# Padded mLSTM scores, five weight buffers, a tap on ScalarE, and a new order in the gate sums and in HGRN

## The chip, the cores and the metric

The kernel runs on one core of a Trainium2 chip. The metric is the device time of one execution in microseconds (us), the median of several runs. TensorE, VectorE, ScalarE and GpSimd appear as PE, DVE, ACT and POOL; SP issues most of the transfers.

## The reference, cut

A sequence of 256 rows of width 1024 passes through two layers, and then through a third block of attention branches and a feed-forward network. Each of the two layers adds a mixer and a feed-forward part, both shifted, scaled and gated by rows that a product with `ada_w` gives:

```
for layer in range(2):
    mod = cond @ ada_w[layer] + ada_b[layer]          # shift1, scale1, gate1, shift2, scale2, gate2
    hn = rmsnorm(x, norm1_w) * (1 + scale1) + shift1
    y = mlstm_mixer(hn) if layer == 0 else hgrn2_mixer(hn)
    x = x + gate1 * y
    hn = rmsnorm(x, norm2_w) * (1 + scale2) + shift2
    y = swiglu(hn) if layer == 0 else moe_swiglu(hn)  # 8 experts, two per row
    x = x + gate2 * y
```

The change is in the two mixers. mLSTM projects its input with `m_w_in`; the columns of queries and keys go through a causal convolution of four taps and SiLU; eight heads form the products of queries and keys, weigh them with decays that come from gate rows and their running maximum, multiply by the values, and are normalized per head; then follows a product with `m_w_out`. HGRN2 forms `f = lb + (1 - lb) * sigmoid(.)` and `k = (1 - lb) * sigmoid(-.)`, takes the logarithm of `f` and its running sums, and multiplies queries and keys with decays.

## The kernel before, in words

The kernel is one program with an order written out by hand for every engine; engines wait for each other on semaphores. All weights are fp32 and are streamed, most in pieces of 1 MB. SP issues each piece (`load`, L498) into the next slot of a ring, `raw`, once the slot is free: for weights of products that is when VectorE has made the low half, for ada weights when VectorE has accumulated the piece. ScalarE makes the high half of a piece (`hi`, L681, `whi<-raw`), VectorE the low half as the difference (`lo`, L2384, `wlo<-raw,whi`), and TensorE takes three matmuls for each product (`three`, L1440 to L1442). The ada weights aren't multiplied on TensorE at first: VectorE multiplies them with the condition and accumulates (L2397, L2399, L2410 to L2413), and TensorE sums the rows at the end (`ada_rows`, L1582; `sum_rows`, L1570).

The mLSTM stage lies from 38 to 178 us. `M_BEFORE` (L132) and `M_SLOTS` (L133) are strings in which a `w` stands for a weight piece and an `a` for an ada piece: the first for the pieces ahead of the heads, the second for the pieces in each of the slots of the heads. SP, ScalarE and VectorE all follow them. The ring has three slots here. TensorE computes the columns of queries and keys (two units each), the gate product (L1831) between them, and the values. VectorE makes the gate rows (L2817 to L2828) with ScalarE's tanh, exponential and logarithm between, and convolves each group q of four banks in `convolve`: the first tap multiplies out of PSUM (L2841), the other three accumulate (L2844). ScalarE applies SiLU. In slot h of the heads TensorE runs `m_scores(h)` (L1857 to L1862: a row product that spreads the running maximum, a product of keys and queries, a causal mask), half a unit of the output gate's product, and `m_values(h - 1)` (L1871 to L1873). Between scores and values stand ScalarE's exponential and VectorE's `m_weights` (L2867), and VectorE divides (L2876 to L2880). A head's queries and keys are 64 rows of the array; the row product has 8 rows. Behind the last scores TensorE sums gate rows (L1582), runs the last values, four filler matmuls (L1545, `keep_busy`), the transposes of the normalized first half (`normed_half(0)`, L1926), six fillers, the two half units of the output projection, and `normed_half(1)`.

The HGRN stage lies from 378 to 540 us. For each half c of the features ScalarE takes two sigmoids (L1150, L1151), scales them to `f` and `k` (L1156, L1161; four operations of 128x256 each) and takes the query's SiLU (L1166). VectorE takes running sums of decays (`decays`, L2993, L2996), and updates the operands level by level (`level_update`, L3006, L3022, L3023) with masks between (`level_mask`, L3038). TensorE runs a level product (L1996) as soon as its operands are there, between the weight units. Operations `h_lo(n)` make the low halves of the weights.

In the experts the rows are dealt to experts. `expert` is the general path, `two_experts` (L1716 in it) the one for the case in which few rows fall to one expert.

## Time and profile before

| | |
|---|---|
| median of 3 runs | 1446.04 us (1446.02 to 1446.37) |
| the profiled execution | 1446.88 us |
| its span | 1445.0 us |
| PE busy | 1402.5 us (97%) |
| DVE busy | 1134.4 us (79%) |
| ACT busy | 784.3 us (54%) |
| POOL busy | 4.4 us |
| read from HBM | 343.66 MB, 239 GB/s |

The span is from the first to the last instruction that the profile shows; 1.88 us of the execution lie around it. Busy times are sums over the whole span, and stages differ, so the windows by stage and the rows of single waits say more than the table. In a row of the time line the first number is the start, the second the length, and a bracket at the end says how long the engine was idle before it and what ended that.

### The profile page before, as it was taken

Reading aid. Unit: us, or ns where it says so; the run is one execution under the profiler, and the core shown is the slowest. Engines: PE = TensorE matmul, PEld = TensorE weight load, DVE = VectorE, ACT = ScalarE, POOL = GpSimd, SP = SyncE. Lnnn points to the kernel's source line nnn. Section 1 sums busy time; section 2 is a strip of 40 time slices with the busy share of each in tenths; the row PEclk is TensorE's granted clock in tenths of the full one; section 3 lists DMA queues with packets and bytes.
Section 4 is the critical chain, followed back from the end, with each engine's and each line's share of the span. In section 5 each row is a group of like instructions: output and inputs, shape, how many; then the busy total and the mean of one; then the engine's idle time right before and its main releaser. Section 6 shows DMA issues by size and latency. Waiting matters only on the chain.

```text
span 1445.0 us, 20755 instructions
## 1 busy us (share of the span) xinstructions
PE 1402.5 (97%) x8152; PEld 1184.1 (82%) x8152; DVE 1134.4 (79%) x1282; ACT 784.3 (54%) x855; POOL 4.4 (0%) x8
## 2 busy tenths in 40 slices
PE   5999999999989999999999999999999999999999
PEld 4877799899887877888888788787887787888887
DVE  3788798887877778988988988988886677666564
ACT  1535443334473656777777678675665443454442
POOL 0000000000000000000000000000000000000000
PEclk9999999999999999999999999999999999999999
DMA  9768679998463465999999999965554335355653
GB/s 356 252 251 278 228 262 337 313 304 298 142 220 117 169 213 160 366 334 310 355 345 306 344 351 339 335 248 171 179 175 146 117 117 175 117 175 192 202 167 109
DMA packets 200465, 345.84 MB, mean 239 GB/s; under 512 B 10593, under 2 KB 89025, under 8 KB 196289
## 3 DMA queue, kind: packets, MB, share of 16 engines
q1 hardware_dynamic: 193392, 338.71, 68.5%
q10 hardware_dynamic: 6992, 6.02, 1.4%
q8 instruction: 55, 0.90, 0.3%
q14 instruction: 26, 0.21, 0.0%
HBM read 343.66 MB, written 1.05 MB: 239 GB/s over the span
## 4 chain that ended last, share of the span: by engine, by line
PE 77%; DVE 11%; issue 4%; ACT 3%; DMA 3%; SPq 1%; DVEq 0%; ACTq 0%
PE ps L1440 20%; PE ps L1442 19%; PE ps L1441 19%; PE ps L1508 5%; DVE wlo L2384 4%; PE ps L1510 3%; ACT whi L681 2%; DMA raw<-in_m_w_in 2%; PE ps L1545 1%; PE ps L1996 1%; DMA Z<-in_ada_w 1%; PE ps L2240 1%; DVE Z L2844 1%; PE ps L2280 1%; PE ps L1486 1%
## 5 line engine op out<-in xcount | busy, mean ns | idle before, releaser
L2384 DVE TENSOR_TENSOR wlo<-raw,whi 128x2048 fp32r<-128x2048 f32 (+2 forms) x201 | 438.8, 2194 | 96.5 <-ACT whi L681 89.6
L681 ACT ACTIVATE whi<-raw 128x2048 fp32r<-128x2048 f32 (+2 forms) x201 | 369.1, 1838 | 255.3 <-PE ps L1442 198.7
L1440 PE MATMUL ps<-whi,AHL 128*128 128x512 f32 (+1 forms) x816 | 322.2, 395 | 7.3 <-DVE wlo L2384 3.8
L1441 PE MATMUL ps<-wlo,AHL 128*128 128x512 f32 (+1 forms) x816 | 312.9, 384 | 0.0
L1442 PE MATMUL ps<-whi,AHL 128*128 128x512 f32 (+1 forms) x816 | 312.8, 383 | 0.0
L1440 PEld LDWEIGHTS ps<-whi,AHL 128*128 128x128 f32 x816 | 154.2, 189 | 46.4 <-DVE wlo L2384 11.1
L1442 PEld LDWEIGHTS ps<-whi,AHL 128*128 128x128 f32 x816 | 154.1, 189 | 28.3
L1441 PEld LDWEIGHTS ps<-wlo,AHL 128*128 128x128 f32 x816 | 154.4, 189 | 24.9
L1440 PE MATMUL ps<-whi,HH 128*128 128x512 f32 x432 | 171.6, 397 | 1.1 <-DVE HL L3419 0.6
L1442 PE MATMUL ps<-whi,HL 128*128 128x512 f32 x432 | 168.4, 390 | 0.0
L1441 PE MATMUL ps<-wlo,HH 128*128 128x512 f32 x432 | 168.4, 390 | 0.0
L1440 PE MATMUL ps<-AHL,whi 128*128 128x256 f32 x480 | 137.9, 287 | 2.7 <-DVE wlo L2384 2.7
L1441 PE MATMUL ps<-AHL,whi 128*128 128x256 f32 x480 | 136.5, 284 | 0.0
L1442 PE MATMUL ps<-AHL,wlo 128*128 128x256 f32 x480 | 136.4, 284 | 0.0
L2384 DVE TENSOR_TENSOR wlo<-acc,whi 128x2048 fp32r<-128x2048 f32 (+1 forms) x48 | 101.0, 2112 | 19.0 <-ACT whi L681 18.1
L1508 PE MATMUL ps<-AHL,whi 128*128 128x512 f32 x320 | 113.2, 399 | 0.0
L681 ACT ACTIVATE whi<-acc 128x2048 fp32r<-128x2048 f32 (+1 forms) x48 | 85.1, 1774 | 35.6 <-PE ps L1442 35.6
L1440 PEld LDWEIGHTS ps<-whi,HH 128*128 128x128 f32 x432 | 81.1, 188 | 21.7 <-DVE wlo L2384 2.4
L681 ACT ACTIVATE whi<-Z 128x2048 fp32r<-128x2048 f32 (+2 forms) x43 | 73.9, 1719 | 45.1 <-PE ps L1442 39.2
L1440 PEld LDWEIGHTS ps<-AHL,whi 128*128 128x128 f32 x480 | 92.7, 193 | 5.0 <-issue 4.1
L1442 PEld LDWEIGHTS ps<-whi,HL 128*128 128x128 f32 x432 | 81.1, 188 | 17.3
L1441 PEld LDWEIGHTS ps<-wlo,HH 128*128 128x128 f32 x432 | 81.2, 188 | 16.2 <-issue 0.2
(400 smaller groups left out, 1910.0 us busy)
## 6 DMA issues: line engine op xcount, KB each, us to landing
raw<-in_ada_w SPq DMA_DIRECT2D x31, 1024.0 KB, 6.2
raw<-in_w_in SPq DMA_DIRECT2D x26, 1024.0 KB, 5.1
raw<-in_moe_w_up SPq DMA_DIRECT2D x24, 1024.0 KB, 7.3
raw<-in_h_w_in SPq DMA_DIRECT2D x16, 1024.0 KB, 5.5
raw<-in_moe_w_gate SPq DMA_DIRECT2D x16, 1024.0 KB, 7.3
raw<-in_moe_w_down SPq DMA_DIRECT2D x16, 1024.0 KB, 6.0
acc<-in_moe_w_down SPq DMA_DIRECT2D x16, 1024.0 KB, 7.7
Z<-in_ada_w SPq DMA_DIRECT2D x14, 1024.0 KB, 7.1
```

Of the source, the lines that this page charges most:

```text
L681: act.activation(whi[:, h, 0:n], w.at[s][:, 0:n], ACT.Copy).then_inc(w_hi, 1)
L1440: pe.matmul(o, sh, mh, start=first, stop=False)
L1441: pe.matmul(o, sh, ml, start=False, stop=False)
L1442: return pe.matmul(o, sl, mh, start=False, stop=last)
L1486: pe.matmul(o, wh[:, k, cut], AH[:, k, :], start=n == 0 and (apart or f == 0), stop=False, skip_group_check=True)
L1508: ins = pe.matmul(ps[:, bank + f, :], wh[:, k, cut], AHL[:, k, :, :].rearrange("p a t -> p (a t)"), start=k == 0, stop=False)
L1510: ins = pe.matmul(ps[:, bank + f, 0:SEQ], wl[:, k, cut], AH[:, k, :], start=False, stop=k == KT - 1)
L1545: pe.matmul(ps[:, bank, 0:SEQ], ident, ones[:, :], start=True, stop=True)
L1996: ins = pe.matmul(o, k, q, start=True, stop=True)
L2240: ins = pe.matmul(ps[:, t_bank_s(gh), c0:c0 + width], q[:, 128 * i:128 * (i + 1)], k[:, 0:width], start=True, stop=not causal)
L2280: ins = pe.matmul(ps[ro:ro + dh, t_bank_o(OUT_OF[gh]), c0:256], v[:, i, dh * h:dh * (h + 1)], pts[:, gh % 2, 256:512 - q0] if i else pts[: ...
L2384: dve.tensor_tensor(wlo[:, h, 0:n], w.at[s][:, 0:n], whi[:, h, 0:n].bitcast(fp), ALU.subtract)\
```

## The change

- **Five buffers.** In the mLSTM stage the ring of weight pieces has five slots (`N_RAW_M`): the three of `raw`, `acc[:, 0, :]`, and eight of the twelve rows of `LF`, which is a plain name for the memory of `HL`. In the FFN behind it two of the additional slots no longer wait for the mixer's end.
- **Padded scores.** All operands have 128 rows. Queries are taken as they lie (two heads in 128 rows); the keys of each head go to a buffer `head_keys` that GpSimd has set to zero, with the head's 64 rows written by ScalarE's SiLU (two operations on 64 rows in place of one). The running maximum is kept as a high and a low part in rows 0 to 7 and 32 to 39 of `high_rows`, and `picks` holds ones for both. VectorE gets a copy of `picks`, a zeroing of `high_rows`, and a subtraction.
- **The first tap on ScalarE.** `first_tap(q)`, four operations of 128x256 out of PSUM; `convolve(q)` on VectorE waits for it and does three taps. One low half more stands ahead of the first convolution.
- **Behind the heads.** `ada_rows` comes after the last values; the four fillers are gone; `normed_half(1)` stands between the two half units of the output projection.
- **HGRN.** The scaling of half 0 moves from ScalarE to VectorE (`forget_scale`, behind `h_lo(4)`); the order of `h_lo`, `level_update`, `level_mask` and `decays` on VectorE is new; on ScalarE `level_out(0, 8)` stands ahead of `value_out(0)`.
- **Experts.** Ten fillers for each tile group in the general path.

```
+N_RAW_M = 5
-                self.slot, self.depth, self.uses = 0, N_RAW, [0] * N_RAW_E
-                self.at = raw_at
+                self.slot, self.depth, self.uses = 0, N_RAW_M, [0] * N_RAW_E
+                self.at = raw_mlstm
...
+            w.free_at[N_RAW] = (ada_used, 3)
...
-            for slot in range(N_RAW, N_RAW_E):
-                w.free_at[slot] = (ts_ready, 4)
+            w.free_at[N_RAW_M] = (ts_ready, 4)
...
+            pool.memset(head_keys, 0.0).then_inc(keys_clear, 1)
...
+            def first_tap(q):
+                act.wait_ge(w_used, 2 * q + 2)
+                for k in range(4):
+                    ins = act.activation(qk[:, kk, :], ps[...], ACT.Identity, bias=..., scale=...)
+                ins.then_inc(conv_first, 1)
...
             act.activation(rows[:, 3, :], rows[:, 3, :], ACT.Ln, bias=1.0).then_inc(g_act, 1)
+            first_tap(0)
             take(M_BEFORE[6:7])
...
             take(M_BEFORE[7:9])
+            first_tap(1)
...
+                    for x in range(2):
+                        half = slice(64 * x, 64 * x + 64)
+                        ins = act.activation(head_keys...[half, :, x, :], qk[half, 4:8, :], ACT.Silu)
...
+                if c == 0:
+                    return
                 act.wait_ge(u_free, 2 * c + 1)
...
+            level_out(0, 8)
             value_out(0)
-            level_out(0, 8)
...
+                keep_busy(w, 10)
                 put_back(pair(w), 1)
...
-                q, k = qk[ro:ro + 64, kt, :], qk[ro:ro + 64, 4 + kt, :]
+                pick = picks[:, h:h + 1].to_broadcast([128, 128])
+                q, k = qk[:, h // 2, :], head_keys[:, h, :]
...
-                if slot == M_HEADS - 1:
-                    p, _ = w.next_pair()
-                    pe.wait_ge(ps_free, p)
-                    pe.wait_ge(ada_used, 16)
-                    ada_rows(6, acc[:, 1, :], 0).then_inc(ada_sum, 1)
                 if slot >= 1:
                     m_values(slot - 1)
+            p, _ = w.next_pair()
+            pe.wait_ge(ps_free, p)
+            pe.wait_ge(ada_used, 16)
+            ada_rows(6, acc[:, 1, :], 0).then_inc(ada_sum, 1)
...
-            keep_busy(w, 4, spare_bank)
...
-            m_unit(w, second_bank, 0, 4, KT)
             pe.wait_ge(ts_ready, 2 * stage[0])
             normed_half(1)
+            m_unit(w, second_bank, 0, 4, KT)
...
+            link(dve.tensor_copy(high_rows[0:8, :], rows[:, 6, :]))
+            dve.tensor_tensor(high_rows[32:40, :], rows[:, 6, :], high_rows[0:8, :].bitcast(fp), ALU.subtract)
...
+            def forget_scale():
+                dve.wait_ge(u_free, 1)
+                for k in range(4):
+                    ins = dve.tensor_scalar(flatA[:, one], flatA[:, one], lbc[...], lbc[...], ALU.mult, ALU.add)
+                both(ins, f_set, 1)
+                for k in range(4):
+                    ins = dve.tensor_scalar(hk[:, one], hk[:, one], lbc[...], None, ALU.mult)
+                ins.then_inc(forget_scaled, 1)
```

SP's loads at the start of the mLSTM stage; each row is a piece, and the name ahead of the arrow is the slot. Before:

```order
L498 DMA raw<-in_m_w_in 128x8x256
L498 DMA raw<-in_ada_w 128x2048 x2
L498 DMA raw<-in_m_w_in 128x8x256 x2
L498 DMA raw<-in_m_w_in 128x4x512 x4
L498 DMA raw<-in_ada_w 128x2048
```

The same place in the changed kernel:

```order
L506 DMA acc<-in_m_w_in 128x8x256
L506 DMA LF<-in_ada_w 128x2048
L506 DMA raw<-in_ada_w 128x2048
L506 DMA raw<-in_m_w_in 128x8x256 x2
L506 DMA acc<-in_m_w_in 128x4x512
L506 DMA LF<-in_m_w_in 128x4x512
L506 DMA raw<-in_m_w_in 128x4x512 x2
L506 DMA raw<-in_ada_w 128x2048
```

The pieces and their order are the same; two of five now go to `acc` and `LF`, so a slot comes round again after five pieces and not after three.

VectorE at the two convolutions (the rows 128x255, 254 and 253 are the taps 1 to 3). Before:

```order
L2384 TENSOR_TENSOR wlo<-raw,whi 128x2048
L2841 TENSOR_SCALAR Z<-ps,vec 128x256 x4
L2844 SCALAR_TENSOR_TENSOR Z<-ps,vec,Z 128x255 x4
L2844 SCALAR_TENSOR_TENSOR Z<-ps,vec,Z 128x254 x4
L2844 SCALAR_TENSOR_TENSOR Z<-ps,vec,Z 128x253 x4
L2384 TENSOR_TENSOR wlo<-raw,whi 128x2048 x2
```

In the changed kernel:

```order
L2413 TENSOR_TENSOR wlo<-acc,whi 128x2048
L2413 TENSOR_TENSOR wlo<-LF,whi 128x2048
L2873 SCALAR_TENSOR_TENSOR Z<-ps,vec,Z 128x255 x4
L2873 SCALAR_TENSOR_TENSOR Z<-ps,vec,Z 128x254 x4
L2873 SCALAR_TENSOR_TENSOR Z<-ps,vec,Z 128x253 x4
L2413 TENSOR_TENSOR wlo<-raw,whi 128x2048
```

The first tap is gone from VectorE, and one low half stands ahead of the first convolution in place of behind it.

VectorE in HGRN, from the end of the running sums to the masks of half 0 (`acc<-acc,AF 128x1024` is `level_update(0, 1)`). Before:

```order
L2996 TENSOR_TENSOR acc<-acc 128x16
L2384 TENSOR_TENSOR wlo<-raw,whi 128x2048
L3006 TENSOR_TENSOR acc<-acc,AF 128x1024
L3038 COPY_PREDICATED Z<-cst,ps 64x8x64 x2
L3022 TENSOR_TENSOR acc<-acc,AF 128x512
L3023 TENSOR_TENSOR acc<-acc,AF 128x512
```

In the changed kernel:

```order
L3037 TENSOR_TENSOR acc<-acc 128x16
L3047 TENSOR_TENSOR acc<-acc,AF 128x1024
L3079 COPY_PREDICATED Z<-cst,ps 64x8x64 x2
L3063 TENSOR_TENSOR acc<-acc,AF 128x512
L3064 TENSOR_TENSOR acc<-acc,AF 128x512
L2413 TENSOR_TENSOR wlo<-raw,whi 128x2048
```

`h_lo(6)` moved from ahead of the first two updates to behind them.

## Rows read from the trace of the kernel before

**Rows 1.** Windows by stage: length, each engine's busy time, granted clock, DMA share, GB/s

```profile
38.00:178.00 140.00, 134.03 (x687) 106.57 (x686) 112.97 (x163) 64.48 (x101) 0.24 (x1) 0.96 0.72 250
378.00:540.00 162.00, 155.34 (x1314) 134.52 (x1314) 126.40 (x161) 89.56 (x135) 3.63 (x2) 1.00 0.54 179
```

**Rows 2.** Time line of PE behind the gate product: start, length, idle before

```profile
56.44 0.35 PE L1440 MATMUL ps<-AHL,whi 128*128 128x256 f32 x1 [2.41 <-DVE wlo L2384]
```

**Rows 3.** Windows around the two dips of the clock (clock third from the end)

```profile
58.00:60.00 2.00, 2.00 (x11) 2.00 (x11) 1.76 (x1) 1.97 (x4) 0.00 (x0) 0.50 0.94 350
62.00:114.00 52.00, 51.62 (x261) 40.65 (x260) 44.71 (x52) 22.54 (x24) 0.00 (x0) 1.00 0.68 248
114.00:122.00 8.00, 7.26 (x23) 5.68 (x22) 7.69 (x16) 2.90 (x4) 0.00 (x0) 0.57 0.79 257
```

**Rows 4.** The chain of waits, ahead of the heads: start, length, what

```profile
86.89 2.36 DVE acc L2399
89.26 6.52 DMA raw<-in_m_w_in
```

**Rows 5.** Windows of the heads on VectorE (third busy time)

```profile
84.68:143.66 58.98, 58.24 (x252) 42.20 (x251) 50.44 (x62) 26.68 (x47) 0.00 (x0) 0.94 0.81 286
120.25:143.66 23.41, 23.41 (x106) 16.49 (x106) 21.84 (x36) 13.09 (x29) 0.00 (x0) 0.97 0.79 269
```

**Rows 6.** Time line of DVE: first split, first tap, and a split in the heads

```profile
54.00 2.29 DVE L2384 TENSOR_TENSOR wlo<-raw,whi 128x2048 fp32r<-128x2048 f32 x1 [5.70 <-ACT whi L681]
...
66.06 1.90 DVE L2841 TENSOR_SCALAR Z<-ps,vec 128x256 f32<-128x256 f32 x4
...
97.76 2.29 DVE L2384 TENSOR_TENSOR wlo<-raw,whi 128x2048 fp32r<-128x2048 f32 x1 [3.45 <-ACT whi L681]
```

**Rows 7.** Time line of ACT: four scaled copies from PSUM in another stage

```profile
381.42 1.93 ACT L735 ACTIVATE AF<-ps,mod,col 128x256 f32<-128x256 f32 x4
```

**Rows 8.** Time line of PE from the last scores on (two records to an fp32 matmul)

```profile
139.66 0.69 PE L1857 MATMUL ps<-Z,cst 8*128 8x256 f32 x2
...
141.97 1.94 PE L1582 MATMUL ps<-acc,ones 128*128 128x512 f32 x4
...
147.71 2.75 PE L1545 MATMUL ps<-ones,cst 128*128 128x256 f32 x12
150.97 0.47 PE L1440 MATMUL ps<-whi,AHL 128*128 128x512 f32 x1 [0.51 <-DVEq L2484]
...
165.62 0.50 PE L1440 MATMUL ps<-whi,AHL 128*128 128x512 f32 x1 [1.63 <-DVE AHL L2475]
```

**Rows 9.** Time line of PE in HGRN: the level products that waited

```profile
413.64 1.15 PE L1996 MATMUL ps<-acc 128*64 128x64 f32 x32 [1.66 <-ACT acc L1166]
...
419.99 1.15 PE L1996 MATMUL ps<-acc 128*64 128x64 f32 x32 [2.13 <-DVE acc L3006]
...
441.75 0.94 PE L1996 MATMUL ps<-acc 128*64 128x64 f32 x25 [0.97 <-DVE acc L3023]
...
460.45 1.15 PE L1996 MATMUL ps<-acc 128*64 128x64 f32 x32 [1.60 <-ACT Z L1186]
```

**Rows 10.** Time lines of ACT and DVE: the forget scaling, and operations near it

```profile
405.69 2.08 ACT L1156 ACTIVATE AF<-AF,col 128x256 f32<-128x256 f32 x4
407.67 1.69 ACT L1161 ACTIVATE acc<-acc,col 128x256 f32<-128x256 f32 x4
...
411.20 2.29 DVE L2384 TENSOR_TENSOR wlo<-raw,whi 128x2048 fp32r<-128x2048 f32 x1 [4.21 <-ACT whi L681]
...
377.40 1.92 DVE L2463 TENSOR_SCALAR TS<-X,col 128x512 f32<-128x512 f32 x4
```

**Rows 11.** Time line of DVE: split 10 of HGRN

```profile
447.65 2.29 DVE L2384 TENSOR_TENSOR wlo<-raw,whi 128x2048 fp32r<-128x2048 f32 x1
```

**Rows 12.** Time line of PE in the experts: the two-expert path

```profile
554.87 0.33 PE L1716 MATMUL ps<-cst,z_back 128*128 128x128 f32 x1 [2.09 <-DVEq L3319]
```

**Rows 13.** Window up to the start of the mLSTM stage

```profile
0.00:38.00 38.00, 21.80 (x308) 16.79 (x309) 13.48 (x32) 8.66 (x12) 0.52 (x5) 0.96 1.00 360
```

More of the change, by code:

```diff
@@ L270, in build @@
         z_back = sb("z_back", [128, 5120], fr)
+        HH = sb("HH", [128, 12, SEQ], fr)
+        HL = sb("HL", [128, 12, SEQ], fr)
         ident = cst[:, C_ID:C_ID + 128]
@@ L462, in after_groups @@
                 w = Walk()
-                w.slot, w.hl, w.pb, w.ada, w.depth = self.slot, self.hl, self.pb, self.ada, self.depth
+                w.slot, w.hl, w.pb, w.ada, w.depth, w.at = self.slot, self.hl, self.pb, self.ada, self.depth, raw_at
                 w.uses = [c + n * (18 // self.depth) for c in self.uses]
@@ L1014, in _ @@
             take(M_BEFORE[7:9])
+            first_tap(1)
             for q in range(2):
                 act.wait_ge(conv_done, q + 1)
-                act.activation(qk[:, 4 * q:4 * q + 4, :], qk[:, 4 * q:4 * q + 4, :], ACT.Silu).then_inc(qk_silu, 1)
+                if q == 0:
+                    act.activation(qk[:, 0:4, :], qk[:, 0:4, :], ACT.Silu).then_inc(qk_silu, 1)
+                else:
+                    act.wait_ge(keys_clear, 1)
+                    for x in range(2):
+                        half = slice(64 * x, 64 * x + 64)
+                        ins = act.activation(head_keys.rearrange("p (k two) t -> p k two t", two=2)[half, :, x, :],
+                                             qk[half, 4:8, :], ACT.Silu)
+                    ins.then_inc(qk_silu, 1)
                 take(M_BEFORE[9 + 2 * q:11 + 2 * q])
@@ L1981, in level_product @@
                     pe.wait_ge(u_free, 2 + 2 * c)
+                    if c == 0:
+                        pe.wait_ge(forget_scaled, 1)
                 else:
@@ L2826, in _ @@
             link(dve.tensor_tensor_scan(rows[:, 6, :], ones[0:8, :], rows[:, 5, :], 0.0, ALU.mult, ALU.max))
-            dve.tensor_copy(high_row, rows[:, 6, :])
+            link(dve.tensor_copy(high_rows[0:8, :], rows[:, 6, :]))
+            dve.tensor_tensor(high_rows[32:40, :], rows[:, 6, :], high_rows[0:8, :].bitcast(fp), ALU.subtract)
             dve.tensor_tensor(rows[:, 7, :], rows[:, 2, :], rows[:, 6, :], ALU.add).then_inc(g_vec, 1)
-            take(M_BEFORE[6:7])
+            take(M_BEFORE[6:8])
             def convolve(q):
-                dve.wait_ge(w_used, 2 * q + 2)
+                dve.wait_ge(conv_first, q + 1)
                 bank = bank_of(w)
-                for tap in range(CONV_K):
+                assert bank == 2 * ((FEATURE_PAIRS[0] + 3 + q) % 4)
+                for tap in range(1, CONV_K):
                     for k in range(4):
@@ L2839, in convolve @@
                         wc = vec[:, V_CONVW + 8 * (CONV_K - 1 - tap) + kk:V_CONVW + 8 * (CONV_K - 1 - tap) + kk + 1]
-                        if tap == 0:
-                            ins = dve.tensor_scalar(qk[:, kk, :], x_, wc, vec[:, V_CONVB + kk:V_CONVB + kk + 1],
-                                                    ALU.mult, ALU.add)
-                        else:
-                            ins = dve.scalar_tensor_tensor(qk[:, kk, tap:], x_, wc, qk[:, kk, tap:], ALU.mult, ALU.add)
+                        ins = dve.scalar_tensor_tensor(qk[:, kk, tap:], x_, wc, qk[:, kk, tap:], ALU.mult, ALU.add)
                     if tap < CONV_K - 1:
@@ L2850, in _ @@
             convolve(0)
-            take(M_BEFORE[7:9])
+            take(M_BEFORE[8:9])
             convolve(1)
```

49 lines of the change are left out of this document (31 added, 18 removed).

## The prediction

> **What bounds the kernel now.** I read the windows by stage first. In the mLSTM stage (38 to 178 us) TensorE is busy 134.03 of 140.00 us at a mean granted clock of 0.96 of full speed, in the HGRN stage (378 to 540) 155.34 of 162.00 at 1.00 [rows 1]. TensorE is thus the bound there, and a change can win in three ways: by filling its gaps (6.0 and 6.7 us), by removing stretches at the lower clock, and by taking work off it. Then I looked for what makes the gaps. Up to 56.44 TensorE waits 2.41 us for the low half of a split weight (`wlo`) [rows 2]; behind that gap the granted clock is 0.50, which is 1.2 of its 2.4 GHz, and after 62 it is 1.00 again, until a mean of 0.57 from 114 to 122 [rows 3]. These waits lead to VectorE, and the chain of waits says why VectorE is late: its accumulation of an ada weight frees a buffer, the transfer into that buffer lasts 6.52 us, ScalarE splits the weight, and only then can VectorE go on [rows 4]. With three buffers a load isn't issued until it is nearly wanted. From its last split before the heads (84.68) to the last head's weights (143.66) VectorE is busy 50.44 of 58.98 us [rows 5]: 8.54 us idle, mostly in such waits (3.45 in one [rows 6]).
>
> **Five buffers and the tap, up to the last head.** I followed VectorE's new order against its old times. Its first split of the stage no longer waits for a transfer issued late (5.70 us idle ahead of it [rows 6]), so TensorE goes from the gate product (which ends at 56.44 - 2.41 = 54.03 [rows 2]) straight into its next unit: no gap, and no half clock behind it, about 4.1 us earlier in all. VectorE gets less out of it, since its gate rows still wait for the gate product; I get -1.9 at its first convolution. Up to the split of 84.68 it also loses the two first taps, 1.90 us each [rows 6]. ScalarE takes them over for about 1.93 per group, the price of four scaled and shifted copies of the same shape [rows 7]; it is busy 64.48 of 140.00 us [rows 1], so it has room, but a split of its own now stands behind the tap and makes VectorE wait some 1.3 us once. So -1.9 - 3.8 + 1.3 = -4.4: that split comes at 80.3. (The padded rows add four small operations on VectorE, about 0.4, inside the 1.9.) From there to 143.66 nothing is removed from VectorE but waits: of the 8.54 us idle [rows 5] I let 0.85 stand (short waits of the last heads, issue) and take off 7.7. The last head's weights start at 143.66 - 4.4 - 7.7 = **131.6**.
>
> **Padded scores.** A slot of TensorE in the last heads is (143.66 - 120.25) / 4 = 5.85 us [rows 5], of which the six score matmuls take 141.97 - 139.66 = 2.31 [rows 8]. A full-row fp32 matmul of 128x256 takes 2.75 / 6 = 0.46 [rows 8], where one over 8 rows takes 0.69. So the two key products (256 and 128 columns) cost some 0.7 in the new form; the two row products, now in the short type, and the two masks I put between 0.2 and 0.5. That is 0.9 to 1.2 in all, a slot of 4.5 to 4.7, and 9 to 11 us less of TensorE over eight heads. I count **none of it as time**: VectorE's work of those four slots is 21.84 us [rows 5], 5.5 a slot, and the change leaves it alone. TensorE alone would be through its last scores by 139.66 - 4.1 - 8 x 1.2 = 126, and before that still without the cold stretch at 114; VectorE's 131.6 is later, so it decides, and TensorE waits some 0.7 to 1.0 us a slot. The price of that idling is the clock: I expect 1.2 GHz in the last heads. The Trainium skill, "TensorE: Matmul & The Clock Gate", "Why this matters for your kernels", says that a matmul contracting over 32 rows takes the same time as one over 128; the rows above differ (0.69 against 0.46). By the rule the padding itself would save nothing, a slot would be some 0.4 us longer, TensorE would idle less, and the rival of the full clock below would have more than its chance.
>
> **Behind the last head.** Old: gate sums (1.94) and values, four fillers, the normalization's transposes, and the output projection starts at 150.97 [rows 8]. New: from 132.2 the last values (about 1.3 at half clock), then the gate sums, 3.5 at half clock, up to 136.9. They cover the work of ScalarE and VectorE between the last head's weights and the normalized features of half 0 (some 2 us). Then the transposes (1.0) to 138.0, and from their end the same chain of ScalarE and VectorE as before (147.71 to 150.97, with the fillers in its shadow [rows 8]): 3.3 us, so **141.3**, or -9.7. With the clock back early it is 140.2, with the clock late 142. The transposes of the second half now stand ahead of the second half unit, which hides their latency: of the wait of 1.63 at 165.62 [rows 8] I take 1.35 off. mLSTM: -9.7 - 1.35 = **-11.0**, between -10 and -12.1.
>
> **HGRN.** Four waits of TensorE add up: 1.66 + 2.13 + 0.97 + 1.60 = 6.36 us [rows 9]. The first two come of ScalarE's chain: sigmoids, 2.08 + 1.69 = 3.77 us of forget scaling, then a split and the query's activation [rows 10]. Moved to VectorE, the scaling stands where VectorE was idle for 4.21 us waiting for that split [rows 10]. Its price there isn't shown: eight operations of 128x256. Four of 128x512 take 1.92 [rows 10], so eight of half the size take between 1.92 (going by elements) and 3.84 (by instructions); I take 2.8, in the middle. That fits into the 4.21, and ScalarE's split ends 3.8 earlier, so the first gap goes, and the second shrinks to about 0.2, as `level_update(0, 1)` no longer stands behind a split. The third goes since the updates 6 and 7 now stand ahead of the second half's decays, the fourth since the output of level 8, which TensorE waits for, comes before the copy of the values on ScalarE. One wait is new: `level_mask(1, 0)` stands behind split 10, which was done by 449.9 [rows 11]; level product (1,1) starts about 1.3 us late. So -6.36 + 0.2 + 1.3 = **-4.9**; with 3.84 for the scaling -3.5; without the new wait -6.4.
>
> **Edits at nothing.** The fillers in the general expert path aren't run: a matmul of the two-expert path stands in the trace [rows 12], and none of the general path's lines does. The memset of the padded keys is on GpSimd, which has nothing else to do at the start; the second key activation waits for it, but only some 75 us later. SP issues the same loads in the same order, and waits less. The fillers dropped behind the heads stood in a wait for VectorE; what they did for the clock is in the half-clock prices above.
>
> **Sum.** 1446.88 (the profiled execution) - 11.0 - 4.9 = 1431.0; the median is 0.84 below that execution, so **1430.1**. In what follows (FFN, experts, attention) nothing is changed.
>
> **Rivals.** *The early loads starve others.* Up to 38 us the DMA engines are full, at 360 GB/s [rows 13]. ScalarE's transfers of gate weights and constants are issued then, and two loads of 1 MB that used to come later now stand beside them: 2.1 MB, 6 us, which VectorE can bear: its casts of the constants are the last it does before it falls idle at 54.00 - 5.70 = 48.3 [rows 6], so they have those 5.7 us to spare. Four loads (4.2 MB) are 12 us: the casts late by 6 more, the split of 54.00 four us late, and the half clock (1.7) kept: 1430.1 + 5.7 = **1435.8**. The Trainium skill, "DMA: Bandwidth & Descriptors", "Issuing engines are not separate DMA queues", says that the transfers of all issuing engines share the same 16 engines and interleave; no row here shows how much a transfer of ScalarE loses to one of SP. *HGRN gives less*: scaling at 3.84, -3.5 in place of -4.9: **1431.5**, and 1433 if the new wait is twice as long. *Full clock in the heads*: gate sums at 1.9 rather than 3.5 and no new wait in HGRN: 1430.1 - 1.6 - 1.3 = **1427.2**. *The buffers don't do it*: the waits are for bandwidth and not for a free buffer. Then the 7.7 shrinks to 2 or so, and the time is about **1436**; against it, the transfer in the chain starts 0.01 us after the accumulation that frees its buffer [rows 4]. *Slower*: TensorE idles a little in every slot, its clock falls in the heads and stays at 1.2 GHz behind them, where TensorE has no gaps. Each us there then brings half a us of work, so 32 us of it eat the 15.9, and 38 make the kernel slower by 0.2%: say **1449**. Against it: behind the gap at 56.44 and in the dip from 114 to 122 the clock was back within 8 us of steady work [rows 3].
>
> **How the numbers follow.** Chances: forecast 0.56 (1427.5 to 1433 by the bounds of its terms), less in HGRN 0.13 (to 1433), full clock 0.10 (down to 1425), starved transfers 0.08, buffers no help 0.09, slower 0.04. Eight in ten: 1426 to 1437. Some 0.2% (2.9 us) is what a measurement of this kernel can tell from no change: faster by more than that 0.95, within it 0.02 (the mild ends of the last two), slower by more 0.03.
>
> **What would show it.** In the trace after: no gap and no half clock at 54 to 62; VectorE nearly without idle time from 80 us on, the last head's weights at about 131.6; TensorE waiting for VectorE in the later slots, at a low granted clock; the output projection from about 141.3; in HGRN no wait of TensorE over 0.5 us but one of about 1.3. I am wrong if VectorE still waits for splits in the heads (buffers), if its casts of the constants come after 50 us (starving), or if the clock is low past 150.

## The result, and the profile after

The changed kernel takes 1437.8 us (median of 5 runs, 1435.0 to 1438.33) where the kernel before takes 1446.04 (5 runs, 1445.71 to 1446.37): a ratio of 0.9944, with an interval of 0.9932 to 0.9955. That is 8.2 us, some half of the 15.9 that were forecast, and 0.8 us above the upper end of the range. A second set of six runs gave 1435.41 against 1444.83, 0.9931 (0.992 to 0.9943).

The profiled execution of the changed kernel took 1435.0 us. The page's head:

```profile
span 1433.2 us, 20730 instructions
...
PE 1392.9 (97%) x8128; PEld 1177.2 (82%) x8128; DVE 1133.1 (79%) x1285; ACT 786.0 (55%) x856; POOL 6.7 (0%) x9
```

Where the 11.8 us between the two spans lie is read from TensorE's time line, at three rows that stand in both programs: the fillers ahead of the FFN (end of the mLSTM stage), the transposes at the start of HGRN, and the router's first product (end of HGRN). Before:

```profile
177.10 4.91 PE L1545 MATMUL ps<-ones,cst 128*128 128x256 f32 x22
378.45 2.01 PE L1556 MATMUL ps<-cst,TS 128*128 128x128 f32 x16 [0.29 <-DVE TS L2463]
548.57 2.17 PE L2143 MATMUL ps<-z_back,t_high 128*128 128x256 f32 x16 [0.31 <-DVE z_back L3258]
```

After, with the rows that answer to [rows 8, 9] between them:

```profile
131.06 0.77 PE L1901 MATMUL ps<-Z 128*128 128x129 f32 x2 [4.52 <-DVE Z L2896]
132.49 2.70 PE L1615 MATMUL ps<-acc,ones 128*128 128x512 f32 x4
138.95 0.47 PE L1473 MATMUL ps<-whi,AHL 128*128 128x512 f32 x1 [0.29 <-DVEq L2513]
163.43 4.91 PE L1578 MATMUL ps<-ones,cst 128*128 128x256 f32 x22
366.48 2.00 PE L1589 MATMUL ps<-cst,TS 128*128 128x128 f32 x16 [0.28 <-DVE TS L2492]
439.10 1.15 PE L2025 MATMUL ps<-acc 128*64 128x64 f32 x32 [1.18 <-DVE Z L3079]
531.76 2.18 PE L2172 MATMUL ps<-z_back,t_high 128*128 128x256 f32 x16 [0.32 <-DVE z_back L3300]
```

| stretch | before | after | difference | forecast |
|---|---|---|---|---|
| up to the end of mLSTM | 177.10 | 163.43 | -13.67 | -11.0 |
| FFN (to the start of HGRN) | 201.35 | 203.05 | +1.70 | 0 |
| HGRN | 170.12 | 165.28 | -4.84 | -4.9 |
| router, experts, attention (to the span's end) | 896.43 | 901.44 | +5.01 | 0 |

Both stages that the change edits give about what was forecast or more. What is missing was lost where TensorE runs the same instructions as before: 6.7 us in the FFN and behind HGRN. Three windows, the first of them ahead of the heads, show the rest as forecast: no half clock at 54 to 62, then TensorE idle and its clock (third from the end) down in one window of the last heads:

```profile
54.00:62.00 8.00, 8.00 (x69) 8.00 (x68) 6.58 (x9) 7.94 (x11) 0.00 (x0) 1.00 1.06 399
126.00:134.00 8.00, 3.48 (x13) 2.47 (x13) 7.55 (x21) 1.71 (x9) 0.00 (x0) 0.58 0.76 264
134.00:142.00 8.00, 7.71 (x36) 5.85 (x35) 5.62 (x14) 3.19 (x14) 0.00 (x0) 0.99 0.00 1
```

VectorE, with the rows that answer to [rows 5, 6, 10]: a low half behind the first tap, the stretch from the last split before the heads to the last head's weights (third busy time), these weights, and the forget scaling.

```profile
64.36 2.29 DVE L2413 TENSOR_TENSOR wlo<-LF,whi 128x2048 fp32r<-128x2048 f32 x1 [1.24 <-ACT whi L690]
79.22:130.36 51.14, 43.08 (x235) 36.44 (x233) 49.92 (x62) 29.43 (x53) 0.00 (x0) 0.97 0.89 330
130.36 0.56 DVE L2896 SCALAR_TENSOR_TENSOR Z<-ps,Z 128x384 f32<-128x384 f32 x1
395.10 1.38 DVE L3024 TENSOR_SCALAR AF<-AF,col 128x256 f32<-128x256 f32 x4
396.51 1.15 DVE L3028 TENSOR_SCALAR acc<-acc,col 128x256 f32<-128x256 f32 x4
```

To find the loss I grouped TensorE's matmuls by line and shape (count, then busy time and mean ns of one). Of the large groups three differ, the products whose operands are the high and low half of the FFN's and experts' activations, `HH` and `HL`. Before:

```profile
L1440 PE MATMUL ps<-whi,HH 128*128 128x512 f32 x432 | 171.6, 397 | 1.1 <-DVE HL L3419 0.6 <-DVE wlo L2384 0.5
L1442 PE MATMUL ps<-whi,HL 128*128 128x512 f32 x432 | 168.4, 390 | 0.0
L1441 PE MATMUL ps<-wlo,HH 128*128 128x512 f32 x432 | 168.4, 390 | 0.0
```

After:

```profile
L1473 PE MATMUL ps<-whi,HH 128*128 128x512 f32 x432 | 173.4, 401 | 0.9 <-DVE HL L3461 0.5 <-DVE wlo L2413 0.4
L1474 PE MATMUL ps<-wlo,HH 128*128 128x512 f32 x432 | 170.6, 395 | 0.0
L1475 PE MATMUL ps<-whi,HL 128*128 128x512 f32 x432 | 170.6, 395 | 0.0
```

They sum to 508.4 us before and 514.6 after, 6.2 more. (The same shape with `AHL` in place of `HH` is 269.8 before and 269.2 after.) A record overlaps the next, so the price of one is read from start to start. In one FFN product, before, ten matmuls lie between these two rows, 2.26 / 10 = 0.226 us each:

```profile
276.28 0.39 PE L1441 MATMUL ps<-wlo,HH 128*128 128x512 f32 x1
...
278.54 0.39 PE L1442 MATMUL ps<-whi,HL 128*128 128x512 f32 x1
```

After, nine lie between these, 2.10 / 9 = 0.233, with TensorE just as busy and at the same granted clock (busy 29.40 of 29.40 us at 1.00 around both places):

```profile
263.62 0.39 PE L1475 MATMUL ps<-whi,HL 128*128 128x512 f32 x1
...
265.72 0.40 PE L1475 MATMUL ps<-whi,HL 128*128 128x512 f32 x1
```

Over the five longest stretches without a break (131 to 143 matmuls) it is 0.2268 to 0.2278 before and 0.2332 to 0.2342 after. What differs is an address. The change needs plain names (`HF`, `LF`) for the memory of `HH` and `HL`, and for that it moves the two lines that allocate these to the end of the list. The lines of the diff that stand ahead of the prediction don't show this edit:

```
         AH, AL = AHL[:, :, 0, :], AHL[:, :, 1, :]
-        HH = sb("HH", [128, 12, SEQ], fr)
-        HL = sb("HL", [128, 12, SEQ], fr)
         acc = sb("acc", [128, 3, UNIT])
...
+            HF = plain.enter_context(nc.sbuf_tensor("HF", [128, 12, SEQ], fp))
+            LF = plain.enter_context(nc.sbuf_tensor("LF", [128, 12, SEQ], fp))
...
         z_back = sb("z_back", [128, 5120], fr)
+        HH = sb("HH", [128, 12, SEQ], fr)
+        HL = sb("HL", [128, 12, SEQ], fr)
```

No memory is new: `head_keys` is a part of `HF`. By the list, `HH` and `HL` move from byte 98688 and 110976 of a partition to 204224 and 216512. Counted from multiples of 256 bytes, they lay at 128 and now lie at 192; the weight halves (`whi` at 24960, `wlo` at 49536) and `AHL` (82304) are at 128 in both, and the buffers in between move by a multiple of 256. The experiments go on from there. In what follows, the place of a buffer is its first byte modulo 256.

### The profile page after: what moved, and what is told of

Same layout as the page of the kernel before. It is cut to its first block, busy times and chain, and to the rows that moved or that the text cites. A ratio compares the mean times of both kernels' runs of the same rounds, so it can differ in the third digit from the quotient of the medians.

```text
span 1433.2 us, 20730 instructions
## 1 busy us (share of the span) xinstructions
PE 1392.9 (97%) x8128; PEld 1177.2 (82%) x8128; DVE 1133.1 (79%) x1285; ACT 786.0 (55%) x856; POOL 6.7 (0%) x9
## 4 chain that ended last, share of the span: by engine, by line
PE 79%; DVE 12%; issue 4%; ACT 3%; DMA 2%; ACTq 0%; DVEq 0%
PE ps L1473 20%; PE ps L1475 19%; PE ps L1474 19%; PE ps L1541 5%; DVE wlo L2413 5%; PE ps L1543 3%; ACT whi L690 2%; DMA raw<-in_m_w_in 1%; PE ps L2025 1%; PE ps L1578 1%; PE ps L2269 1%; PE ps L1519 1%; PE ps L1528 1%; PE ps L1521 1%; PE ps L1589 1%
## 5 line engine op out<-in xcount | busy, mean ns | idle before, releaser
L2413 DVE TENSOR_TENSOR wlo<-raw,whi 128x2048 fp32r<-128x2048 f32 (+2 forms) x194 | 422.8, 2190 | 79.0 <-ACT whi L690 72.2
L690 ACT ACTIVATE whi<-raw 128x2048 fp32r<-128x2048 f32 (+2 forms) x194 | 355.9, 1835 | 233.0 <-PE ps L1475 193.9
L2413 DVE TENSOR_TENSOR wlo<-acc,whi 128x2048 fp32r<-128x2048 f32 (+1 forms) x53 | 112.4, 2128 | 22.9 <-ACT whi L690 21.5
L690 ACT ACTIVATE whi<-acc 128x2048 fp32r<-128x2048 f32 (+1 forms) x53 | 94.7, 1787 | 39.7 <-PE ps L1475 36.6
L2413 DVE TENSOR_TENSOR wlo<-Z,whi 128x2048 fp32r<-128x2048 f32 (+2 forms) x43 | 87.7, 2039 | 8.8 <-ACT whi L690 7.0
```

The source lines that it names most:

```text
L690: act.activation(whi[:, h, 0:n], w.at[s][:, 0:n], ACT.Copy).then_inc(w_hi, 1)
L2413: dve.tensor_tensor(wlo[:, h, 0:n], w.at[s][:, 0:n], whi[:, h, 0:n].bitcast(fp), ALU.subtract)\
```

## The experiments

All kernels compute the full result. A price in us that is taken from two ratios is their difference times 1446; that of the changed kernel against its first and its second set is 0.9944 and 0.9931. A stage's end is the start of the fillers ahead of the FFN.

**The changed kernel once more**, for the scatter.

> The changed kernel once more, for a second profile and more times. The profiled execution of the changed kernel took 1435.0 us, its other four 1437.5 to 1438.3. Theory A: the clock falls in the waits of the last heads (0.58 from 126 to 134 us) and how long it stays low differs from one execution to the next; then this profile, if it lies near 1438, shows more of a low clock between 110 and 150 us than the first one, and the rest of the two traces agrees within 0.5 us. Theory B: the spread is elsewhere (start, experts, attention); then the mLSTM stage ends at the same time in both profiles (the fillers ahead of the FFN's start at 163.4).

1435.41 us, as told above. In its profiled execution the mLSTM stage ended at 164.98 and not at 163.43. The clock explains most of it: behind the same idle stretch it came back later. (The two spans differ by 2.6 us; 1.1 of that lies behind HGRN and isn't explained.)

```profile
126.00:134.00 8.00, 3.72 (x14) 2.96 (x15) 7.55 (x21) 1.71 (x9) 0.00 (x0) 0.53 0.83 295
134.00:142.00 8.00, 7.71 (x31) 5.16 (x30) 4.82 (x13) 3.06 (x12) 0.00 (x0) 0.83 0.02 5
```

The gate sums took 3.62 us there, 2.70 in the first. In eight profiles of kernels that leave this stage alone (those of the changed kernel among them) its end lies between 163.43 and 166.11 (mean 164.9); a single profile can't price an edit here to better than some 2 us.

**Another place for `HH` and `HL` in the changed kernel.**

```
+            plain.enter_context(nc.sbuf_tensor("gap", [128, 16], fp))     # ahead of HF
+        sb("gap2", [128, 16])                                             # ahead of HH
```

> The changed kernel with 64 unused bytes ahead of HH and HL, so that both start at a multiple of 128 bytes, as in the kernel before (address 204288 rather than 204224); nothing else moves. In the profiled execution of the changed kernel every stretch of products with HH and HL as stationary operand ran at 0.234 us per matmul against 0.228 before, 5 to 5.5 us over the kernel. Theory A: the start at an odd multiple of 64 bytes costs this; then those stretches return to 0.227 to 0.228 and the time is some 5.4 us lower than the changed kernel's (about 1432.4 for a median of 1437.8). Theory B: it is the new region of memory, next to Z and the high end, whatever the alignment; then 0.234 stays and the time too.

1433.24 us, 0.992 (0.9907 to 0.9934), by the ratio 1.6 us below the second set, with intervals that overlap. The products are nearly as slow as in the changed kernel, 0.2323 to 0.2333 from start to start:

```profile
L1477 PE MATMUL ps<-whi,HL 128*128 128x512 f32 x432 | 170.6, 395 | 0.0
```

`HH` is now at place 0, a whole multiple of 512 bytes, and it didn't help: that `HH` has to stand on a multiple of some power of two fell.

**The new place in the kernel before.**

```
+        sb("gap", [128, 16])      # ahead of HH
+        sb("gap2", [128, 16])     # behind HL
```

> The kernel before, with HH and HL moved up by 64 bytes and the buffers behind them by 128, so that these two alone start at an odd multiple of 64 bytes (98752 rather than 98688). Theory A (alignment): the stretches with HH and HL go from 0.228 to 0.234 us per matmul and the time rises by about 5.4 us, to 1451.4. Theory B (the region of memory): nothing changes, 1446.0.

1451.16 us, 1.0044 (1.0031 to 1.0057): a shift of `HH` and `HL` by 64 bytes (of the buffers behind them by 128), with no instruction changed, cost the kernel before 6.4 us, and the group rows are those of the changed kernel; the same shape with `AHL` stays at 269.7 us. So the address is the cause, and not the change's buffers, loads or order.

```profile
L1444 PE MATMUL ps<-whi,HL 128*128 128x512 f32 x432 | 170.7, 395 | 0.0
```

This execution shows something more. Its mLSTM stage is that of the kernel before, instruction for instruction, and yet neither of the two dips of [rows 3] is there (two windows below), VectorE's first split starts at 50.83 and not at 54.00 [rows 6], and the stage ends at 173.82 and not at 177.10.

```profile
58.00:62.00 4.00, 4.00 (x36) 4.00 (x35) 3.85 (x7) 3.97 (x4) 0.00 (x0) 1.00 0.71 250
...
114.00:122.00 8.00, 8.00 (x39) 6.02 (x38) 7.79 (x12) 4.15 (x12) 0.00 (x0) 1.00 0.83 267
```

**`HH` and `HL` at place 128**, in two ways: `cond` and `crowded` allocated behind `HL` (`HH` at 204160), and the same with a gap of 256 bytes ahead (204416).

```
-        cond = sb("cond", [128, KT])
-        crowded = sb("crowded", [128, 1], i32)
...                                                     # behind HL:
+        cond = sb("cond", [128, KT])
+        crowded = sb("crowded", [128, 1], i32)
```

> The changed kernel with two small buffers moved from ahead of HH and HL to behind them, so that HH, HL and the other large buffers start 64 bytes lower: at 384 beyond a multiple of 1024, the same as the split weights and as HH and HL in the kernel before (204160; the changed kernel has 448 beyond, 204224, and e_align had 512). Theory A2: a product runs slower when stationary and moving operand start at different places within such a stretch, so that here the products with HH and HL return from 0.234 to 0.228 us per matmul: some 5.3 us less than the changed kernel, near 1430 to 1432. Theory B: it is the region at the high end of the memory: 0.234 stays, and the time of the changed kernel (1435.4 to 1437.8).

> As e_hh384, but HH and HL alone 256 bytes higher: 640 beyond a multiple of 1024, which is the same place as the weights within 256 bytes, another within 512. If what counts is the place within 256 bytes or less, 0.228 us per matmul as in e_hh384 (5.3 us less than the changed kernel); if within 512 or more, 0.233 to 0.234; under theory B 0.234 in both.

1429.88 us, 0.9891 (0.9874 to 0.9908), and 1428.82, 0.9892 (0.9876 to 0.9908). In both a matmul is back at 0.2267 to 0.2278 us, and the group row of the second is that of before:

```profile
L1477 PE MATMUL ps<-whi,HL 128*128 128x512 f32 x432 | 168.4, 390 | 0.0
```

The two lie 256 bytes apart, so it is the place within 256 bytes that counts. By the ratios the loss in the changed kernel is 5.6 to 7.7 us.

**The absolute place, or that against the weights?** This kernel is the first of those two, with 64 bytes ahead of the very first buffer: all buffers move to place 192, `HH` back to 204224, where it was slow.

```
+        sb("front", [128, 16])    # ahead of raw
```

> e_hh384 with 64 unused bytes ahead of the first buffer, so that all large buffers start 64 bytes higher, HH and HL at 204224 and 216512 as in the changed kernel, and the weights move with them (192 beyond a multiple of 256, all). If what counts is that stationary and moving operand start at the same place within 256 bytes, the products stay at 0.228 us per matmul and the time stays near e_hh384 (1428.8 to 1429.9). If it is the address of HH and HL themselves, 0.234 and 5 us more, near 1435.

1430.57 us, 0.9887 (0.9873 to 0.9902), and the products stay at the fast price:

```profile
L1476 PE MATMUL ps<-whi,HL 128*128 128x512 f32 x432 | 168.4, 390 | 0.0
```

So the same address is slow beside weights at another place and fast beside weights at its own.

**Scores without padding.** The old score matmuls, with their 64 and 8 rows, in the changed kernel.

```
-                pick = picks[:, h:h + 1].to_broadcast([128, 128])
-                q, k = qk[:, h // 2, :], head_keys[:, h, :]
+                q, k = qk[ro:ro + 64, kt, :], head_keys[ro:ro + 64, h, :]
...
-            link(dve.tensor_copy(high_rows[0:8, :], rows[:, 6, :]))
-            dve.tensor_tensor(high_rows[32:40, :], rows[:, 6, :], high_rows[0:8, :].bitcast(fp), ALU.subtract)
+            dve.tensor_copy(high_row, rows[:, 6, :])
```

> The changed kernel with the scores of the kernel before: 64-row products of queries and keys (from the same padded buffer), the 8-row fp32 row products, and without VectorE's operations for high_rows and picks. Theory A: VectorE sets the pace of the heads, so TensorE's 9 to 11 us of work come back without moving the end, TensorE idles less and keeps its clock: the last head's weights stay within 1 us of 130.4, the stretch from 126 to 134 shows 1.00, and the time is 0 to 3 us lower than the changed kernel's. Theory B: the padding is worth its work: the heads end 5 us or more later, 1443 or above.

1437.82 us, 0.995 (0.9938 to 0.9962): 2.4 above the changed kernel's second set, on the same chip, and 0.9 to 2.7 by the ratios, whose intervals overlap. The trace is clearer. From 110 to 134 us TensorE is busy throughout, at full clock, and VectorE waits for it by way of ScalarE's exponential; the last head's weights come at 134.31, 4.0 later than in the first profile of the changed kernel and 3.4 later than in the second (130.90).

```profile
126.00:134.00 8.00, 8.00 (x42) 5.74 (x40) 7.69 (x16) 4.81 (x10) 0.00 (x0) 1.00 0.73 263
```

```profile
109.84 0.47 ACT L1093 ACTIVATE Z<-ps,col 128x256 f32<-128x256 f32 x1 [2.05 <-PE ps L1896]
...
110.66 0.56 DVE L2897 SCALAR_TENSOR_TENSOR Z<-ps,Z 128x384 f32<-128x384 f32 x1 [2.01 <-issue]
...
134.31 0.56 DVE L2897 SCALAR_TENSOR_TENSOR Z<-ps,Z 128x384 f32<-128x384 f32 x1
```

So the new scores do carry time, less than the second expectation and more than the first. With the waits for weights gone, the old scores would make TensorE the later engine. Of the 3.4 to 4.0 us in the heads, the full clock behind them gives some back (the gate sums take 1.88 us in place of 2.70 and 3.62). The run undoes two things at once, the padding to 128 rows and the short type of the row products (fp32r in place of fp32). Read from start to start, the six score matmuls of a slot took 2.31 us before and 1.02 after (116.70 to 117.72); of the 1.29 between, 0.76 are the row products, 0.42 the key products and 0.11 the masks.

**Three buffers in place of five.**

```
-N_RAW_M = 5
+N_RAW_M = 3
...                  # the list of slots and the FFN's first waits for them, as before
```

> The changed kernel with three weight buffers in the mLSTM stage as before, everything else as changed. Theory A: the buffers are what took VectorE's waits away; they return, the last head's weights come 8 to 10 us later than at 130.4 to 130.9, and the time is 7 to 10 us above the changed kernel's (1443 to 1446 beside its 1435.4). Theory B: the transfers lack bandwidth or the waits were shortened by the other edits; then under 3 us.

1443.81 us, 0.9984 (0.9975 to 0.9993): 5.8 to 7.7 us of the gain are the buffers'. The waits of [rows 6] are back, and the last head's weights come 10.6 later than in the first profile with five:

```profile
95.79 2.29 DVE L2413 TENSOR_TENSOR wlo<-raw,whi 128x2048 fp32r<-128x2048 f32 x1 [3.69 <-ACT whi L690]
...
111.23 2.29 DVE L2413 TENSOR_TENSOR wlo<-raw,whi 128x2048 fp32r<-128x2048 f32 x1 [3.04 <-ACT whi L690]
...
141.00 0.56 DVE L2896 SCALAR_TENSOR_TENSOR Z<-ps,Z 128x384 f32<-128x384 f32 x1
```

**The first tap back on VectorE** (`first_tap` gone, `convolve` with all four taps).

```
-                for tap in range(1, CONV_K):
+                for tap in range(CONV_K):
```

> The changed kernel with the first tap back on VectorE. Theory A: VectorE is the bound of the stage from the convolutions to the last head, so its 3.8 us come back less the 1.2 that it now waits for ScalarE's split behind the tap: the last head's weights at 132.9 to 133.5, and 2 to 3 us above the changed kernel. Theory B: a wait somewhere ahead of the heads takes it up: under 1 us.

1439.39 us, 0.9952 (0.9938 to 0.9966): 1.2 to 3.0 us, with intervals that overlap. In the trace VectorE's 3.8 us come back as a wait of TensorE ahead of the heads, and as later heads (134.47, where the eight profiles with the changed stage have 130.33 to 131.90):

```profile
85.65 0.50 PE L1460 MATMUL ps<-whi,AHL 128*128 128x512 f32 x1 [2.18 <-DVE wlo L2400]
```

```profile
134.47 0.56 DVE L2886 SCALAR_TENSOR_TENSOR Z<-ps,Z 128x384 f32<-128x384 f32 x1
```

**HGRN as before** (scaling on ScalarE, the old order on VectorE).

```
-                if c == 0:
-                    return
...
-            forget_scale()
+            h_lo(6)
```

> The changed kernel with HGRN as before (forget scaling of half 0 on ScalarE, the old order on VectorE and ScalarE). Theory A: HGRN's edit is worth what the stage shows, 4.8 us between the transposes at its start and the router's first product (170.12 before, 165.28 changed): that stretch is back at 170, with the four waits of TensorE, and the time is 4 to 5 us above the changed kernel's. Theory B: part of it is given back later, as the next stage waits for something else: under 3 us.

1441.24 us, 0.9975 (0.9963 to 0.9987): 4.5 to 6.4 us. The four waits of [rows 9] are back at 1.49, 2.12, 0.97 and 1.60. The stretch took 172.0 us and not 170, as the clock of this execution fell to 0.79 from 408 to 416 us, around the second wait; in the kernel before it stayed at 1.00. Two of the waits:

```profile
403.77 1.15 PE L2021 MATMUL ps<-acc 128*64 128x64 f32 x32 [1.49 <-ACT acc L1197]
...
452.11 1.15 PE L2021 MATMUL ps<-acc 128*64 128x64 f32 x32 [1.60 <-ACT Z L1217]
```

**Gate sums back in the last slot**, ahead of the last two values, as in the kernel before.

```
                 if slot == M_HEADS - 1:
+                    p, _ = w.next_pair()
+                    pe.wait_ge(ps_free, p)
+                    pe.wait_ge(ada_used, 16)
+                    ada_rows(6, acc[:, 1, :], 0).then_inc(ada_sum, 1)
```

> The changed kernel with the gate sums back ahead of the last two heads' values, where TensorE now waits 3.2 us for VectorE. Theory A: behind the heads they cost 2.5 to 3.6 us of the path (at the low clock), here they fill a wait: the output projection starts 2 to 3.5 us earlier than 139.0 to 140.5, and the time is 2 to 3 us lower than the changed kernel's. Theory B: they stood well behind, as the path there is VectorE's and ScalarE's (normalization) anyway: the wait moves on to the normalized features, under 1 us.

1433.86 us, 0.9922 (0.9908 to 0.9936). The sums now lie in TensorE's wait for the weights, at full clock, and the transposes come 1.5 us earlier than in the first profile of the changed kernel (135.02). They run at a low clock, though (0.81 from 134 to 142 us), and the output projection starts at 138.58, against 138.95 and 140.52 in the changed kernel's two profiles:

```profile
122.75 1.98 PE L1615 MATMUL ps<-acc,ones 128*128 128x512 f32 x4
...
133.55 1.94 PE L1954 MATMUL ps<-cst,TS 128*128 128x128 f32 x8 [0.37 <-DVE TS L2930]
```

The stage ends at 163.16, below all eight of the unchanged stage, 0.3 below the lowest and 1.7 below their mean. Moving the sums behind the heads seems to have lost some 1.5 us; the intervals of the times overlap, so this is likely and not shown.

**No fillers in the general path.**

```
-                keep_busy(w, 10)
```

> The changed kernel without the ten fillers of the general expert path. Theory A: they aren't run and cost nothing: the time of the changed kernel within 1 us, and the wait of TensorE ahead of the first expert stays somewhere between the 2.0 and 3.0 us of the profiles so far. Theory B: the longer code ahead of the two-expert path makes TensorE's way to it longer (2.09 and 2.21 in the two profiles with the old code, mostly 2.4 to 3.0 with the new): the wait is back at 2.1 to 2.2 and the time 0.7 us lower.

1438.72 us, 0.995 (0.9933 to 0.9966), within the scatter of the changed kernel: no effect that can be measured. The wait ahead of the first expert was 2.62 us, within the 2.0 to 3.0 of the others.

**All that helps, and fillers in the wait.** `HH` at 204160, gate sums back, and fillers of TensorE in the last two values, behind their wait for the state.

```
+                keep_busy(w, {6: 2, 7: 9}.get(h, 0), bank)    # in m_values, behind the wait for head_out
```

> e_hh384 and e_sums_back together, and fillers ahead of the last two values (two and nine matmuls of 128x256) in the bank that these will write. If the low clock from 120 to 140 us is what the waits cost: no clock under 0.95 there, and 1 to 2 us less than the two changes alone; in all 7 to 9 us less than the changed kernel, near 1428. If fillers only delay the values, the time of the two changes alone, near 1430.

1430.73 us, 0.9899 (0.9884 to 0.9914), no better than the place alone. The fillers of the last values began only when the wait was nearly over, at 130.97, and took 7.14 us; the values themselves, which start at 131.03 to 132.60 in the profiles of the unchanged stage, started at 137.94:

```profile
130.97 7.14 PE L1578 MATMUL ps<-ones,cst 128*128 128x256 f32 x18 [3.63 <-DVE TS L2911]
```

**The same, with the fillers ahead of that wait.** `HH` at 204416, gate sums back, and eight fillers ahead of the last values' wait, into the bank of scores that were already read.

```
+                if h == M_HEADS - 1:
+                    keep_busy(w, 8, m_bank_s(M_HEADS - 2))    # ahead of the wait for head_out
```

> e_hh128 with the gate sums back ahead of the last two values, and eight fillers of 128x256 behind the values of head 6, in a bank that is free by then, where TensorE waits 4 us for VectorE. If the low clock there is worth something, the windows from 126 to 142 us show it above 0.9, the output projection starts 2 to 3 us earlier than in e_hh128, and the time is 1 to 3 us below 1428.8. If not, it equals e_hh128 with the sums moved (1427 to 1429).

1427.0 us (1426.32 to 1428.05), 0.9867 (0.9853 to 0.9881): below both kernels, 19.2 us below the kernel before. The clock no longer falls in the window of the last values (0.97), but it does in the next (0.82), so the 0.9 expected up to 142 is met in half. The output projection starts at 138.10, 2.6 earlier than in the kernel with the place alone (140.70), and the stage ends at 162.75:

```profile
126.00:134.00 8.00, 5.82 (x34) 4.93 (x33) 7.55 (x21) 1.71 (x9) 0.00 (x0) 0.97 0.78 270
134.00:142.00 8.00, 8.00 (x33) 6.70 (x32) 6.73 (x19) 4.51 (x14) 0.00 (x0) 0.82 0.01 3
```

```profile
126.42 3.62 PE L1580 MATMUL ps<-ones,cst 128*128 128x256 f32 x16
...
131.11 0.46 PE L1905 MATMUL ps<-Z 128*128 128x129 f32 x2 [1.07 <-DVE Z L2901]
```

Its interval overlaps that of the place alone, so what sums and fillers add to it together (some 3.5 us by the ratios) stays less sure than the rest. The fillers' own share isn't shown: with the sums alone the stage ended only 0.4 later, at 163.16.

## Why the prediction was right in its parts and wrong in its sum

**The step that failed** is the last sentence of the sum: "In what follows (FFN, experts, attention) nothing is changed." No instruction of TensorE's is, but the diff moves the two lines that allocate `HH` and `HL`, by a distance that is no multiple of 256 bytes, and 1296 matmuls get dearer: 264 in the FFN, 96 in HGRN, the others behind it. The term that was put at nothing measured 6.4 us in the kernel before and 5.6 to 7.7 in the changed one. With the buffers at their old place against the weights, the changed kernel's ratio is 0.9887 to 0.9892, and the forecast of 1430.1 was 0.9890 of 1446.04. That it agrees so closely is in part luck, as single terms below miss by up to 2.4 us. None of the rivals had this. The two whose times are nearest to the result, starved transfers (1435.8) and buffers that don't help (1436), are not what happened: the window from 54 to 62 has no half clock, and the waits of [rows 6] are gone. The casts of the constants did wait 1.35 us for their transfer, but were done at 48.5 us (48.3 before), ahead of the 50 that was named as the sign of starving.

**Buffers.** Right. No gap and no half clock from 54 to 62, and without the two additional buffers 5.8 to 7.7 us are lost. The loads ran ahead and did no harm that shows.

**First tap.** Right in kind. ScalarE's four operations took 1.89 and 1.91 us (1.93 was taken), the wait behind them was 1.24 (1.3 was taken). Worth 1.2 to 3.0 in the end, not clear of the noise, where -3.8 + 1.3 = -2.5 was counted on VectorE.

**Last head's weights.** Forecast 131.6, measured 130.36 and 130.90. The split at 84.68 came at 79.22 (80.3 was forecast), and from there to the last head VectorE's idle time fell from 8.54 to 1.22 us (0.85 was forecast). TensorE's waits for it weren't spread over the slots with 0.7 to 1.0 us each: they were 0.64, 3.22 and 4.52 us, the last two in the last two heads. The step "I count none of it as time" for the padding was wrong: it compared VectorE's work with TensorE's after the padding, and didn't ask what TensorE would take without it. [Rows 5] had the answer: in the last four slots TensorE was busy 23.41 of 23.41 us, so once VectorE's waits go it becomes the bound. The new scores are worth 0.9 to 2.7 us. The wrong step didn't spoil the sum, because the 7.7 us of waits that I let vanish wouldn't all have vanished without them. TensorE's saving itself was read well, 1.02 us for the scores of a slot (0.9 to 1.2 was forecast), though one of its rows was not: 0.69 for the 8-row matmul is its whole length and 0.46 for the full one the distance from start to start. From start to start it is 0.62 (139.66 to 140.28, before) against 0.49 for a key product on 128 rows (117.09 to 117.58, after).

**Behind the last head.** Forecast: gate sums 3.5 at half clock, output projection from 141.3 (140.2 with the clock back early, 142 with it late). Measured 2.70 and 138.95 in the first profile, where the clock was back at once; 3.62 for the sums in the second, with the stage's end 1.55 later. The heads' clock fell as said (0.58 and 0.53), and it was back within the next windows in both; the rival that it stays low didn't happen. The order itself, sums behind the heads, likely cost more than it hid. The transposes of the second half came without a wait, as forecast.

**mLSTM as a whole.** -13.67 in the pair of profiled executions, -11.0 forecast. But 3.3 of that pair belongs to the one execution of before: in another of the same stage the dips at 58 and 114 weren't there, the gap at 56.44 was 0.80 and not 2.41, and the end was at 173.82. From that to the mean of eight, the gain is 173.8 - 164.9 = 8.9. So most of the 4.1 us that I took from the gap and half clock at 56.44 was the price of that execution, not of every one. The times say more for the stage: the kernels with `HH` at its old place gain 15.6 to 16.3 by their ratios, and less HGRN's 5.5 (below) that leaves 10.1 to 10.8 (each ratio to some 2 us), within the bounds of -10 and -12.1. Which of the two is nearer isn't settled, as one profile of the kernel before stands for the 173.8.

**HGRN.** Right: -4.84 against -4.9, and -5.5 without the address (from 366.55 to 531.18 in the kernel with `HH` at 204416, 164.63 us), as 96 of the dearer matmuls lie in this stage. One wait was left, 1.18 us (about 1.3 was said) at the level product behind the mask named. The forget scaling took 1.38 + 1.15 = 2.53, within the bounds of 1.92 and 3.84, and 0.27 below the value taken.

**Fillers in the general path.** Nothing, as said.

The undo runs are no close test of the sum. Buffers, HGRN, new scores and tap together are 12.3 us against the first set of the changed kernel and 19.8 against the second; less the address (7.6 and 5.7) and some 1.5 for the gate sums, that leaves 3.2 and 12.6, where 8.1 and 10.0 were measured. The size is right, the spread is that of the two sets, and parts that are undone one at a time needn't add up: with three buffers and all else changed, the mLSTM stage ended at 174.17, no earlier than the better execution of the kernel before (173.82). What of the mLSTM stage's scatter comes from the transfers at the start, and why the clock comes back earlier in one execution than in another, stays open.

## What to carry to other kernels

When a change moves, adds, drops or resizes a buffer in the list of allocations, look at where it and all others come to lie, and compare the mean time of every large group of matmuls before and after, also in stages that the diff leaves alone; keep operands of the same product at the same place modulo 256 bytes. Before a dip of the clock or a gap of one profile is priced, see whether a second execution of the same code has it. Read the whole diff, not only the edits to instructions. Work that TensorE is spared counts as nothing only if TensorE has idle time in that stretch after the other waits are gone, not before.

## What the hardware showed that was not expected

In stretches of 131 to 143, a 128x512 fp32 matmul took 0.2267 to 0.2278 us from start to start when the stationary operand (`HH`, `HL`) and the moving one (the weight halves) began at the same place modulo 256 bytes, and 0.2323 to 0.2342 when they began 64 or 128 bytes apart, at the same granted clock: some 2.5% of each product. Four placements at equal places (128 and 192; distances that are even and odd multiples of 256 bytes) were fast, three at unequal ones slow. What in the chip does it was not found; distances of 32 and 192 bytes weren't tried.
